# Hybrid attention layer: the second norm's tiles turned by TensorE, or stored and read back by transposing transfers

**Profiler page.** How to read it: one execution, slowest core, us unless ns; L and a number is a source line. 1 busy time by engine, 2 the same in 40 slices (tenths; PEclk the granted TensorE clock), 3 DMA queues, 4 the chain that set the end, 5 groups by cost and what they waited for, 6 DMA issues and landing times.

```text
span 973.3 us, 16466 instructions; the slowest of 8 cores (962.8 to 973.3 us)
## 1 busy us (share of the span) xinstructions
PE 936.5 (96%) x5686; PEld 447.9 (46%) x5686; DVE 392.6 (40%) x601; ACT 332.3 (34%) x540; POOL 254.6 (26%) x310
## 2 busy tenths in 40 slices
PE   3799999999999999999899999999999999999998
PEld 1356554444554545444344444444444444444443
DVE  2366548656555555786653221111111111111111
ACT  1466546367777787022232210011100111011100
POOL 3277658834222232654431500000000000000000
PEclk9799999999999999999999999999999999999999
DMA  8678556478745953687779891200022000310012
GB/s 179 193 167 166 94 108 105 78 147 182 155 92 113 216 129 109 149 203 199 222 211 212 178 164 45 110 20 1 1 87 87 1 1 1 115 59 0 1 44 86
DMA packets 62978, 107.78 MB, mean 111 GB/s; under 512 B 21937, under 2 KB 37809, under 8 KB 62514
## 3 DMA queue, kind: packets, MB, share of 16 engines
q1 hardware_dynamic: 50658, 70.41, 24.0%
q0 software_dynamic: 12240, 36.31, 23.2%
HBM read 107.84 MB, written 27.83 MB: 139 GB/s over the span
## 4 chain that ended last, share of the span: by engine, by line
PE 84%; DMA 10%; DVE 2%; POOL 2%; issue 1%; ACT 1%; SPq 1%; DVEq 0%; POOLq 0%; ACTq 0%
PE ps L572 31%; PE ps L661 16%; PE ps L339 13%; PE ps L462 11%; DMA out<-xt 4%; DMA xt<-xe 3%; PE ps L542 3%; PE ps L414 2%; PE ps L479 2%; PE ps L438 1%; DMA gl<-gts 1%; POOL rstd L1088 1%; PE ps L495 1%; PE ps L526 1%; PE ps L518 1%
## 5 line engine op out<-in xcount | busy, mean ns | idle before, releaser
L572 PE MATMUL ps<-hT,WGU 128*128 128x512 bf16 x1408 | 306.0, 379 | 0.0
L572 PEld LDWEIGHTS ps<-hT,WGU 128*128 128x128 bf16 x1408 | 137.5, 98 | 165.2
L995 ACT ACTIVATE sgb<-ps 128x512 f32<-128x512 f32 x88 | 52.5, 597 | 359.6 <-PE ps L572 359.6
L799 DVE TENSOR_TENSOR uT<-ps,sgb 128x512 bf16<-128x512 f32 x88 | 60.9, 692 | 248.4 <-ACT sgb L995 248.4
L661 PE MATMUL ps<-WD,uT 128*128 128x512 bf16 x704 | 152.6, 379 | 0.0
L462 PE MATMUL ps<-hT,wgr 128*128 128x512 bf16 x512 | 133.0, 382 | 0.4 <-DVE qq L698 0.4
L661 PEld LDWEIGHTS ps<-WD,uT 128*128 128x128 bf16 x704 | 69.0, 98 | 83.0
L1088 POOL TENSOR_TENSOR rstd<-ssq,mhalf 128x10 f32<-128x10 f32 (+2 forms) x36 | 96.1, 2670 | 38.8 <-DVE ssq L685 38.8
L1103 POOL TENSOR_SCALAR sg<-th 128x512 bf16<-128x512 f32 x64 | 41.4, 650 | 134.4 <-ACT th L944 89.6
L871 DVE TENSOR_TENSOR x2t<-ps,x2t 128x1024 f32<-128x1024 f32 x16 | 19.6, 1225 | 131.4 <-PE ps L661 131.4
L462 PEld LDWEIGHTS ps<-hT,wgr 128*128 128x128 bf16 x512 | 39.5, 97 | 51.8 <-issue 19.3
(11 more groups left out here) (104 smaller groups left out, 942.5 us busy)
## 6 DMA issues: line engine op xcount, KB each, us to landing
xt<-xe SPq DMA_DIRECT2D x30, 512.0 KB, 5.8
WGU<-w_gu POOLq DMA_DIRECT2D x22, 512.0 KB, 9.2
gts<-sg SPq DMA_DIRECT2D x64, 128.0 KB, 3.9
gl<-gts SPq DMA_DIRECT2D x32, 256.0 KB, 5.8
out<-xt SPq DMA_DIRECT2D x16, 512.0 KB, 7.0
x2t<-out SPq DMA_DIRECT2D x16, 512.0 KB, 3.2
out<-x2t SPq DMA_DIRECT2D x16, 512.0 KB, 2.7
WD<-w_dn POOLq DMA_DIRECT2D x22, 256.0 KB, 19.6
```

The lines of the kernel that those rows point to most:

```text
L572: ins = PE.matmul(bank(2 * s + half), lhsT=WGU[j][:, half, c, :], rhs=hT[:, c, u * 512:(u + 1) * 512], start=(c == 0), stop=(c == 7))
L799: DVE.tensor_tensor(out=uT[j][:], in0=bank(2 * s + 1), in1=sgb[s][:], op=ALU.mult).then_inc(s_u, 1)
L995: ACT.activation(out=sgb[s][:], in_=bank(2 * s), func=AF.Silu).then_inc(s_silu, 1)
```

**Starting point.**

| | before |
|---|---|
| median of the runs | 973.79 us |
| profiled execution, its time | 974.33 us |
| its span, slowest core (core 6) | 973.3 us |
| spans of the eight cores | 962.8 to 973.3 us |
| TensorE busy, share of the span | 936.5 us, 96% |
| gate-and-up products (L572) | 306.0 us in 1,408 instructions |
| down products (L661) | 152.6 us in 704 |
| VectorE, ScalarE, GpSimd busy | 40%, 34%, 26% |
| chain that ended last | TensorE 84%, DMA 10% |
| store of x (512 KB), issue to landing, median | 7.0 us |
| load of a down weight, issue to landing, median | 19.6 us |
| transposing transfer of q (128x512, from SBUF), issue to landing, median | 2.4 to 2.5 us |

**Reference program.**

```python
h  = rms_norm(x, norm_mix)
P  = h @ W_in                       # q, k, v of two attentions, two gates
A  = neighbourhood_attention(...)   # 8 heads, 2-D window, relative bias
Bm = sliding_window_attention(...)  # +-128 tokens, sink, T5 bias
y  = sigmoid(g_a) * (A @ W_branch_a) + sigmoid(g_b) * (Bm @ W_branch_b)
x  = x + y @ W_out
h  = rms_norm(x, norm_ffn)
u  = silu(h @ W_gate) * (h @ W_up)  # hidden width 2816
x  = x + u @ W_down                 # x: (2, 8192, 1024) float32
```

**Change tried.** The scaled tiles 4 to 15 are stored by SyncE into a scratch `h2s` in DRAM; TensorE and ScalarE turn tiles 0 to 3 alone. Once the stores and all down weights have landed, SyncE issues twelve transposing loads from the scratch into `hT`, ahead of its output stores. The gate-and-up products of units 1 to 3 wait for four of these each. Buffer `h2b` comes free when its store has landed, from tile 6 on. The last two down weights, which lie over `gvec`, wait for the stores of all tiles.

```diff
+    h2s = nc.dram_tensor("h2s", [12, 128, 1024], BF16).ap()
...
+    s_h2st = [sem("h2st%d" % i) for i in range(2)]
+    s_h2u = {u: sem("h2u%d" % u) for u in range(1, 4)}
...
-    TR_AT = {STEPS.index(("X", t, 1)) + 5: t for t in range(NT)}
+
+    TR_AT = {STEPS.index(("X", t, 1)) + 5: t for t in range(4)}
...
-            if j == 0:
-                PE.wait_ge(s_h2T, 4 * u + 4)
+            if k == 0:
+                PE.wait_ge(s_h2T, 4)
+            elif j == 0:
+                PE.wait_ge(s_h2u[u], 64)
...
-                if u == 0 and j == NG + 2:
-                    h2_turn(14)
-                    h2_turn(15)
...
                 if tile == 0:
-                    PE.wait_ge(s_h2T, 16)
+                    PE.wait_ge(s_h2T, 4)
...
-            if t >= 2:
+            if t >= 6:
+                DVE.wait_ge(s_h2st[t % 2], 16 * ((t - 6) // 2 + 1))
+            elif t >= 2:
                 DVE.wait_ge(s_h2tr, t - 1)
...
-            if t >= 2:
+            if t >= 6:
+                ACT.wait_ge(s_h2st[t % 2], 16 * ((t - 6) // 2 + 1))
+            elif t >= 2:
                 ACT.wait_ge(s_h2tr, t - 1)
...
-                if u == 0 and j == NG + 2:
-                    h2_copy(14)
-                    h2_copy(15)
...
-        POOL.wait_ge(s_h2T, 16)
+        for i in range(2):
+            POOL.wait_ge(s_h2st[i], 96)
         for j in (18, 19):
             load_wd(j)
...
+        def h2_store(t):
+            SP.wait_ge(s_h2, t + 1)
+            SP.dma_start(out=h2s[t - 4], in_=h2b[t % 2][:]).then_inc(s_h2st[t % 2], 16)
+
+        def h2_load(t):
+            SP.dma_start(out=hT[:, :, t * 128:(t + 1) * 128], in_=h2s[t - 4],
+                         transpose=True).then_inc(s_h2u[t // 4], 16)
...
-            if i in H2_AT and H2_AT[i] + 4 < NT:
-                x2_load(H2_AT[i] + 4)
+            if i in H2_AT:
+                if H2_AT[i] >= 4:
+                    h2_store(H2_AT[i])
+                if H2_AT[i] + 4 < NT:
+                    x2_load(H2_AT[i] + 4)
...
+        h2_store(15)
         x2t_load(0)
         x2t_load(1)
+
+        SP.wait_ge(s_gmm, NGATE)
+        for i in range(2):
+            SP.wait_ge(s_h2st[i], 96)
+        for j in range(6):
+            SP.wait_ge(s_wd[j], 16 * min(4, NFC - 4 * j))
+        for t in range(4, NT):
+            h2_load(t)
         for tile in range(NT):
             SP.wait_ge(s_fin, tile + 1)
```

**Forecast.** TensorE was taken as the bound, hardly ever stopping around the change. From 974 us, about 8 us came off for transposes and waits and 4 us were added for late down weights: 970 us, between 957 and 1000.

**After the run.** New time over old: 1.0077, so slower.

The changed kernel took 979.1 us in the median of its runs, the kernel before 973.0 us beside it: ratio 1.0077, 95% interval 1.0057 to 1.0096. It is slower, by 0.8%. Some executions ran in a slower state, at a lower granted clock on the cores of one die; every ratio, and every median and mean in the experiments, leaves them out (of the two medians above only the 973.0 us has one in it, and is 972.2 us without).

What follows compares the result with a forecast made beforehand.

Steps and rivals of the forecast that it cites:

- TensorE stood 5.3 us in three waits, of which I keep 3.: TensorE's waits for the scaled tile in front of a transpose: 3 of 5.3 us counted as gained.
- Twelve tiles give 5.3 us.: TensorE's chain: removing the transposes of twelve tiles, at 0.45 us each, frees 5.3 us.
- The weights some 4 us later, and TensorE waits 4 to 5 us for them.: First down tile: the stores delay the down weights; TensorE, 8 us earlier, waits about 4 to 5 us there.
- Four tiles in 19 us, no wait.: Before the second gate-and-up stretch, near 587 to 623 us: four tiles' transposing loads take 19 us, no wait expected.
- The rival story: Transposing reads two to three times slower hold SyncE's output stores; TensorE waits 25 us or more, about 1000 us; slower: 0.24.
- The bytes: Twelve stores of 256 KB, 3.1 MB, add 15 to 19 us of transfer time in nearly full DMA engines.

**Why the prediction was wrong.**

It forecast 970 us, 4 us less than before. The kernel took 979.1 us, 6.1 us more than the 973.0 us beside it (ratio 1.0077, 1.0057 to 1.0096), inside the range of 957 to 1000 us and on the other side of no change.

**The main cause is a wait that was not in the sum.** The change makes a buffer of a scaled tile come free when its store has landed, where before it came free when TensorE had read it. There are two such buffers, and the square-sum of the tile two later writes into one. SyncE issues the stores in program order behind its waits for the stores of x (each load of x waits for the store issued just before it), and issued that of tile 4 14.8 us after the tile was scaled; it landed 6 us later. ScalarE stood 33.3 us in three waits for stores on the slowest core, 25 to 36 us on every core, VectorE's residuals came late, and TensorE stood 13.2 us, after which its products ran at the lower clock for a while (3.57 us for eight instead of 1.89). With four buffers for the scaled tiles and nothing else changed the kernel took 970.2 us, ratio 0.9997 (0.9979 to 1.0016): the wait cost 0.80%, the whole loss. With two buffers and the stores issued by ScalarE as soon as a tile was scaled it took 969.0 us, 0.9976 (0.9957 to 0.9994), and ScalarE waited for no store: the lateness of the issue made the wait.

**"TensorE stood 5.3 us in three waits, of which I keep 3."** Of TensorE's waits for a scaled tile ahead of a transpose, the prediction counted 3 us as gained, since the transposes go. This is the step that failed: the new wait in the step list stands in the sum at nothing, without a reason. The prediction took waits away and added none, though the diff writes the new one out, at the square-sum and at the scaling. It rested on the reading that TensorE hardly ever stops around the change, and that was read from the chain of waits from 530 us on; nine of the twelve stores are issued ahead of that, from 460 us on. On the slowest core 5.3 us of waits became 13.2. The sum of that core is then, by rows: waits +7.9 us, transposes -5.3 us, the lower clock about +3 us (some 5 us of stretched products now against some 2 before), and 0.9 us by which this core was already behind when the output products began, together +6.5 us, where the first down tile begins 6.5 us later. The 3 us of waits that it counted as gained did not come either: with the stores left out as well, TensorE still waited 0 to 4.2 us a core, against 0 to 5.3 in the kernel before.

**"Twelve tiles give 5.3 us."** Right in size. Without stores and their waits the kernel took 967.6 us (0.9950), by the ratio 4.9 us less than before. With SyncE's load of x moved one tile down its list, so that it waits for a store issued a tile earlier, leaving out the transposes and adding no store was worth 4.9 us in the mean span of the eight cores (964.1 to 959.2 us), and 0.37%, about 3.6 us, in the time of the slowest core, where the intervals are as wide as the difference.

**"The weights some 4 us later, and TensorE waits 4 to 5 us for them."** The twelve stores were to delay the down weights, and TensorE to meet them in the first down tile. It waited for the weights in none of the profiled runs, on no core. In the changed kernel the weights were in at 590.5 us, when the first transposing load went out, and TensorE came at 595.7. Where TensorE came 8 us earlier than before (at 580.9 us, in the changed kernel with the load of x one tile later), the weights were in at 576.7. The term was a false alarm: by the program the first down weights are loaded when the last output product is done, so they move with TensorE (their first load went out at 543.1 us before and at 550.5 us after, the first down tile began at 589.2 and 595.7).

**"Four tiles in 19 us, no wait."** The transposing loads for unit 1 were to land before its gate-and-up products. Right, and on the safe side: twelve transposing loads of 256 KB were issued in 16.3 us, and each landed 4.1 us (median) after its issue. The rival story, slow transposing reads that hold up the output stores, did not happen.

**The bytes.** The prediction priced 3.1 MB as 15 to 19 us of transfer time, and let them act only on the down weights. Their effect lay in the step list: with the load of x moved, the kernel with the stores took 965.5 us and the one without 963.0, by the ratios 0.27% (1.1 us in the mean span of the cores). The trace of the kernel before had shown the sore place. Its chain of waits there runs from one store of x (`out<-xt`) through SyncE's next load of x (L1280) to the next store, and SyncE stood 82.5 us in twelve waits for stores of x between 400 and 560 us:

```profile
411.37 16.26 DMA out<-xt
427.75 0.33 SPq L1280
...
429.02 6.21 DMA out<-xt
435.36 0.33 SPq L1280
...
437.52 12.30 DMA out<-xt
449.94 0.33 SPq L1280
```

```profile
SPq L1278 <- DMA out<-xt: 82.5, 12, 14.1
```

A new transfer was appended to a queue that was already behind.

SyncE lost time waiting, not issuing. The Trainium skill, "DMA: Bandwidth & Descriptors", section "Anatomy of one DMA — SWDGE (gpsimd) path", which follows a transfer issued by GpSimd, says of the DMA engines that they do not wait on semaphores: any such wait happens on the issuing engine's sequencer, before dispatch. The trace of SyncE's queue agrees, with 76.9 us of waits for stores of x and the 14.8 us between the scaled tile and its issue. The same page of the Trainium skill, "Issuing engines are not separate DMA queues", says that starting transfers from several engines only saves the usually small time of the issue. Here the measurement differs: an issue took 0.34 us, but moving the stores from SyncE to ScalarE brought the ratio from 1.0077 to 0.9976, because it left SyncE's waits behind.

**What to carry to other kernels.**

When a buffer's release moves from a reader on an engine to the landing of a store, price the release: when the issuing queue gets to that store, plus its landing, against the time until the buffer is written again. Read the issuing queue's own waits before adding to it; if it waits for the store that it has just issued, everything behind is late, and moving one load a tile down was worth 0.56%, about 5.4 us, in the kernel before without any other change. Here the transposing loads, issued when the weight loads were done, cost no wait; the stores ahead of them, in a stretch whose DMA engines were 0.7 to 1.0 busy, were the part that cost.

**What was not expected of the hardware.**

The landing of the 256 KB store hardly depended on the queue or on how late it was issued: the medians of the eight cores are 6.5 to 7.9 us from SyncE when late, 6.7 to 8.4 us from SyncE on time (with the load of x moved), and 5.5 to 7.6 us from ScalarE. With four buffers they are 8.2 to 11.3 us; why was not tried. Twelve transposing loads, 3.1 MB in DRAM, took about 20 us from the first issue to the last landing (16.3 us of issues and 4.1 us of landing), some 155 GB/s, of which the issues on SyncE are the larger part.
